# Reordering four GpSimd weight sums in a 7-product matmul block

## The edit

Of a block's four sums, the in-place one is made first and waits only for the block's weights. Then comes XT2, which waits for the second product of the block before (the old XT2's only use) and is made from quarter (0, 0) and the in-place sum. XT1, which waits for the fifth product as it did, is made third, as XT2 minus quarter (1, 1). XT4 is last, as it was. TensorE's waits follow the new order: k = 3 needs one sum, k = 4 three.

```diff
-            def add(dst, x, y):
+            def add(dst, x, y, op=ALU.add):
 
-                g_.tensor_tensor(dst, x, y, ALU.add).then_inc(weight_sums, 1)
+                g_.tensor_tensor(dst, x, y, op).then_inc(weight_sums, 1)
 
             def sum_weights(name, i):
 
                 b, n = AT[name, i], FAST[name, i]
                 XT1, XT2, XT4 = sums_of(name, i)
                 pool.wait_ge(w_loaded[b % RING], 16 * (b // RING))
+                add(quarter(b, 0, 1), quarter(b, 0, 1), quarter(b, 1, 1))
+                pool.wait_ge(weight_sums, WSUMS * n + 1)
+                if n:
+                    pool.wait_ge(group_done, product(*FAST_BLOCKS[n - 1], 2))
+                add(XT2, quarter(b, 0, 0), quarter(b, 0, 1))
+                pool.wait_ge(weight_sums, WSUMS * n + 2)
                 if n:
                     pool.wait_ge(group_done, product(*FAST_BLOCKS[n - 1], 5))
-                add(XT1, quarter(b, 0, 0), quarter(b, 0, 1))
-                pool.wait_ge(weight_sums, WSUMS * n + 1)
-                add(XT2, XT1, quarter(b, 1, 1))
-                add(quarter(b, 0, 1), quarter(b, 0, 1), quarter(b, 1, 1))
-                pool.wait_ge(weight_sums, WSUMS * n + 2)
+                add(XT1, XT2, quarter(b, 1, 1), ALU.subtract)
                 if n:
                     pool.wait_ge(group_done, product(*FAST_BLOCKS[n - 1], 6))
                 add(XT4, XT2, quarter(b, 1, 0))
...
                         elif k == 3:
-                            pe.wait_ge(weight_sums, WSUMS * n + 3)
+                            pe.wait_ge(weight_sums, WSUMS * n + 1)
                             pe.wait_ge(forms_ready, 8 if made == 4 else made + 3)
                             pe.wait_ge(sums_out, SUMS * n + 1)
                         elif k == 4:
+                            pe.wait_ge(weight_sums, WSUMS * n + 3)
                             if n:
                                 pe.wait_ge(sums_out, SUMS * n)
```

## The program it belongs to

```python
z, xbc, dt, q, k, v, ig, fg, og, up, gl = jnp.split(u @ lw['w_in'], _IN_OFFSETS, axis=-1)
...
merged = (g[:, :, 0] * (y_ssd @ lw['w_br_ssd'])
          + g[:, :, 1] * (y_m @ lw['w_br_mlstm'])
          + g[:, :, 2] * (y_pool @ lw['w_br_pool']))
```

## Baseline

| | before |
|---|---|
| time, median of 3 runs (range) | 1354.77 us (1352.65 to 1355.27) |
| profiled execution: its time, its span | 1353.9 us, 1351.8 us |
| TensorE matmul busy | 1256.9 us, 93% |
| VectorE busy | 638.5 us, 47% |
| ScalarE busy | 247.0 us, 18% |
| GpSimd busy | 342.5 us, 25% |
| mean granted TensorE clock | 0.984 |

### One profiled run, no edit

How to read it: one execution, slowest core, us unless ns; L and a number is a source line. 1 busy time by engine, 2 the same in 40 slices (tenths; PEclk the granted TensorE clock), 3 DMA queues, 4 the chain that set the end, 5 groups by cost and what they waited for, 6 DMA issues and landing times.

```text
span 1351.8 us, 15196 instructions
## 1 busy us (share of the span) xinstructions
PE 1256.9 (93%) x5860; PEld 910.3 (67%) x5860; DVE 638.5 (47%) x1158; ACT 247.0 (18%) x399; POOL 342.5 (25%) x350
## 2 busy tenths in 40 slices
PE   5989999999999999999999999999999989999954
PEld 2677878877777888888788766666668744444421
DVE  0776654555347133236557555554464481111117
ACT  1121221121111010012222122221100111111114
POOL 0424326970002243431111034433200010000020
PEclk9999999999999999999999999999999999999987
DMA  9711323222523222323122355439660545999833
GB/s 389 283 63 65 125 69 96 69 76 78 194 85 144 94 69 88 102 96 86 44 87 74 125 157 187 163 119 341 251 280 35 207 171 201 345 348 353 314 135 132
DMA packets 46615, 214.26 MB, mean 159 GB/s; under 512 B 5457, under 2 KB 19121, under 8 KB 32329
## 3 DMA queue, kind: packets, MB, share of 16 engines
q1 hardware_dynamic: 32720, 158.18, 32.7%
q0 software_dynamic: 13824, 55.13, 11.4%
HBM read 181.60 MB, written 32.05 MB: 158 GB/s over the span
## 4 chain that ended last, share of the span: by engine, by line
PE 75%; DVE 12%; DMA 9%; ACT 2%; issue 2%; POOL 1%; SPq 0%; DVEq 0%; ACTq 0%; POOLq 0%
PE PS L796 30%; PE PS L742 17%; PE PS L1314 6%; PE PS L1215 4%; DMA proj<-in_wexp 3%; PE PS L1332 3%; DMA ring<-in_wstream 3%; PE PS L1160 1%; DMA G<-in_rowv 1%; PE PS L900 1%; DMA ring<-in_wexp 1%; PE PS L931 1%; PE PS L814 1%; PE PS L1090 1%; PE PS L849 1%
## 5 line engine op out<-in xcount | busy, mean ns | idle before, releaser
L796 PE MATMUL PS<-uT,ring 128*128 128x272 f32 x736 | 186.0, 399 | 6.5 <-ACT proj L1395 4.0
L796 PEld LDWEIGHTS PS<-uT,ring 128*128 128x128 f32 x736 | 139.1, 192 | 40.6 <-issue 6.0
L742 PE MATMUL PS<-proj,ring 128*128 128x272 f32 x512 | 121.5, 393 | 1.6 <-ACT proj L1504 1.6
L742 PE MATMUL PS<-uT,ring 128*128 128x272 f32 x512 | 120.7, 393 | 0.0
L742 PEld LDWEIGHTS PS<-uT,ring 128*128 128x128 f32 x512 | 96.4, 190 | 23.9 <-issue 5.2
L742 PEld LDWEIGHTS PS<-proj,ring 128*128 128x128 f32 x512 | 96.3, 190 | 22.9 <-ACT proj L1504 2.1
L534 POOL TENSOR_TENSOR shared<-ring 128x512 f32<-128x512 f32 x16 | 20.4, 1275 | 235.7 <-PE PS L796 189.0
L1314 PE MATMUL PS<-proj,work 128*128 128x512 f32 x160 | 71.4, 599 | 4.3 <-DMA proj<-in_wexp 4.3
L796 PE MATMUL PS<-proj,ring 128*128 128x272 f32 x288 | 71.9, 395 | 1.8 <-DVE proj L1763 1.3
L534 POOL TENSOR_TENSOR work<-ring 128x512 f32<-128x512 f32 x22 | 28.5, 1293 | 172.4 <-PE PS L796 172.3
L796 PEld LDWEIGHTS PS<-proj,ring 128*128 128x128 f32 x288 | 54.1, 190 | 15.4 <-issue 4.3
(11 more groups left out here) (511 smaller groups left out, 2040.7 us busy)
## 6 DMA issues: line engine op xcount, KB each, us to landing
ring<-in_wstream SPq DMA_DIRECT2D x79, 1024.0 KB, 4.9
proj<-in_wexp SPq DMA_DIRECT2D x10, 3072.0 KB, 13.8
ring<-in_wexp SPq DMA_DIRECT2D x6, 3072.0 KB, 11.9
expert_rows<-proj SPq DMA_DIRECT2D x16, 512.0 KB, 13.0
proj<-in_caug POOLq DMA_DIRECT2D x10, 514.0 KB, 6.0
out_cm_s<-proj POOLq DMA_DIRECT2D x10, 514.0 KB, 7.9
proj<-in_wstream SPq DMA_DIRECT2D x4, 1024.0 KB, 9.2
expert_rows<-proj POOLq DMA_DIRECT2D x1, 4096.0 KB, 13.4
```

The source lines that it names most:

```text
L742: last = mm(acc(mi)[:, h, :], wblk(b % RING, kt, mi), rhs[:, kt, h * HALF:(h + 1) * HALF], start=kt == 0, stop=kt == KT - 1)
L796: last = mm(PS[:, bank, 0:HALF], w[:, q, :], t[:, q, :], start=new and q == 0, stop=q == 3, skip_group_check=True)
```

## On the chip

Run time went up by 0.57%.

| | before | after |
|---|---|---|
| median of 7 runs each (range) | 1354.12 us (1352.01 to 1356.94) | 1361.78 us (1358.51 to 1365.10) |
| ratio after / before, 95% interval | | 1.0057 (1.0038 to 1.0076) |
| profiled execution: its span | 1351.8 us | 1359.7 us |
| TensorE matmul busy | 1256.9 us | 1260.5 us |
| VectorE busy | 638.5 us | 653.7 us |

The kernel became slower by 0.57%, about 7.7 us. GpSimd makes the same number of sums and is busy 4.4 us longer; VectorE, whose program was not touched, is busy 15.2 us longer.

The account below looks back on a forecast made before the run. TensorE was taken to bound the kernel where the change acts; 0.4 to 0.8 us from the row vectors' loads and 0.3 us net from collisions made a gain of about 1 us: 1353.8 us, range 1350.8 to 1356.2 us.

Parts of the forecast that it names:

- earlier sums release nothing: Whole span: TensorE waits for a weight sum once, for 0.2 us, so sooner sums release almost nothing directly.
- 0.4 to 0.8 us from the row vectors' loads: Behind the mLSTM stretch's last sums: row-vector loads start about 1.5 us sooner, cutting TensorE's 0.8 us wait by 0.4 to 0.8.
- the collisions as 0.3 us of net gain: VectorE's tail of a head: sooner sums leave 0 to 1 us of collisions, early sums may cost as much; net 0.3 us.
- The way to the other side: Head boundaries: early sums slow VectorE's combining about 1.1 us at each of four heads, about 1358.5 us; slower by over 0.2%: 0.08.

## Looking back

### Why the prediction was wrong

I forecast 1353.8 us, a gain of about 1 us; the kernel took 1361.78 us against 1354.12 us.

**The main cause.** The in-place sum and XT2 now start as soon as their inputs allow, and so beside VectorE's work on SBUF operands, at places where TensorE waits for VectorE. Many VectorE operations are held while the GpSimd sum runs: at the first of the four mLSTM heads a 32 x 32 scaling took 2.03 us in place of 0.17, a 128 x 512 product soon after it 1.63 in place of 0.69, and TensorE's wait there grew from 1.27 to 3.99 us. With the first sum held back to the old moment, and the new order, dependencies and subtraction all kept, the kernel took 1354.67 us, 0.9997 of the kernel before. With the old order and 60 extra sums at the early moment that nothing waits for, it took 1374.77 us (1.0148); with zero fills at the same places, 1355.56 us (1.0001).

**Right: earlier sums release nothing.** I wrote that TensorE waits for a weight sum only once, for 0.2 us, so that sums made sooner gain almost nothing directly. That wait vanished, and no other wait for GpSimd appeared.

**Wrong: 0.4 to 0.8 us from the row vectors' loads.** I reckoned that GpSimd would be free some 1.5 us sooner behind the last sums of the mLSTM stretch, that the loads of the row vectors behind them would start as much sooner, and that TensorE would wait that much less. They were issued at 920.84 us in place of 914.59 us, 6.25 us later where TensorE was 7 us later, so about 0.8 us sooner relative to it: GpSimd now waited 1.08 us for TensorE's last product of the stretch. But VectorE's first use of the rows then waited 1.39 us for the landing where it had waited 0.40 us. An earlier issue was not an earlier landing: the term was not a gain, and about 1.0 us of loss stands in its place. Why the transfer took longer was not tested; with zero fills in place of the extra early sums, and these loads issued as before, the wait was 0.97 us, so part of it can be chance.

**Wrong, and the step that failed: the collisions as 0.3 us of net gain.** I had seen that a VectorE operation took 1.81 us beside a sum and 0.70 us without, and set what leaves against what comes as if they balanced. They don't, because the places differ in what waits for them. Among the blocks that form q, k, v and o eight VectorE products went from 0.79 us to between 1.08 and 1.44 us and cost nothing, as TensorE was busy for all of the stretch from 440 to 595 us. At the scan steps (610 to 737 us) a gain of about 0.9 us and a loss of about 0.75 us took turns. At the first head, and in the first ten blocks, which the forecast left out, VectorE was already what TensorE waited for, and its delay reached TensorE: 4.36 us at the head (2.7 us of wait and 1.6 us of lower clock) and 4.25 us in the first ten blocks. Another 4.83 us came at the end of the heads, of which about 1 us is the later landing told above and 1.7 us a lower clock. With the early start in the first ten blocks alone the kernel took 1357.72 us (1.0021), and its trace shows the loss there and not at the head.

**The way to the other side was right in kind, and wrong in place and size.** I named early sums beside VectorE's combining of products at four head boundaries, at 1.1 us each, 1358.5 us in all, as the strongest way to a slower kernel (four times 1.1 us on 1354.77 us would be 1359.2 us). That a sum beside VectorE's work costs time was right. But the combining operations were not what was held: all 190 took 0.44 us before and after. From 772 to 905 us, where the boundaries between the heads lie, the time changed by 0.13 us in all; the way into the first head cost 4.36 us, as two operations close together were held there, by 1.86 and 0.94 us. And I priced the wait alone: after 3.99 us of idle time TensorE's granted clock was 0.50 until about 777 us, which added 1.6 us. At 946 us, too, a longer wait (2.91 us in place of 0.82) was followed by a clock of 0.50, from 947.7 to 951.1 us, for about 1.7 us more. That this second fall of the clock came from the wait is not shown: with the early start in the heads and behind them alone the same wait was 2.69 us and the clock behind it stayed at 1.00.

**A knock-on that no term held.** At 943.24 us the sums of the second block of the mLSTM branch's output projection (br1), released by the landing of their weights in both kernels, met a VectorE addition of 128 x 544 (0.72 us, then 1.82 us). Before, that addition had ended at 935.90 us, 0.07 us ahead of the first of these sums at 935.97 us. VectorE had slipped by 0.8 us more than the landing, and that was enough to collide; the 1.1 us reached TensorE at 946 us.

### What to carry to other kernels

Before moving work on GpSimd to an earlier moment, read from the timeline what VectorE does at the new moment, and whether TensorE waits for VectorE there; that GpSimd is idle, and that nobody waits for it, says nothing about the price. Where VectorE is on the path, a wait that holds GpSimd back can be worth keeping, and a place where TensorE has no idle time is the place to put such work. Price a new wait of some microseconds with the slower clock that may follow it, from a row of the same trace.

### What the runs showed of the hardware

A short VectorE operation that is held lasts until the GpSimd sum ends, whatever its own size: one of 32 x 1 took 1.70 us in place of 0.15, and ended 0.02 us after the sum. Not every operation is held. VectorE's combining operations of 128 x 272, with one input in PSUM and one in SBUF, never changed: all 190 took 0.44 us before, after, and with 60 extra sums. In the changed kernel 25 reciprocals and batch-norm steps that ran beside a sum kept their length within 8%. Products of 128 x 511 with two inputs in SBUF took 0.75 us beside zero fills and up to 1.65 us beside sums.

At the first head TensorE's granted clock fell to 0.50 in the three traces in which it had waited 3.96 to 3.99 us there, and stayed at 1.00 in the four in which it had waited 1.26 to 1.59 us.

The Trainium skill, page "SBUF — State Buffer", section "Who interferes with whom", says that a VectorE instruction with two SBUF inputs contends with a GpSimd instruction that reads SBUF and not with one that only writes it, and that the one that comes second is blocked for the whole instruction. For operations with two SBUF inputs these traces agree: 0.75 us beside fills, 1.65 us beside sums, an end of the 32 x 1 product 0.02 us after that of the sum, and 0.44 us with an input in PSUM. Copies and scalings with one input, held here too, are not covered by that sentence, and which operation came second cannot be read off the recorded starts.
